# Memory attention over pairs of token tiles, with the softmax scaled before its transposes

## The edit

The attention goes over 8 units of two tiles. The query projection and the value product handle 256 tokens at a time. VectorE multiplies the probabilities by the reciprocal sums in bf16 in SBUF ahead of their transposes. In the value product the values are the standing operand and 256 tokens of mPT stream, so that its result is already transposed; ScalarE copies it from PSUM to omemT, and the transposes of mO and mO itself are gone. mqT and mP now lie in the last 256 columns of omemT and ohgT, which adds a few waits. The tables of times are changed with it, also for other streams.

```diff
-    "M": (0.0, 2.5, 5.0, 6.4, 8.9, 11.4),
+    "M": (0.0, 3.0, 5.4, 7.0, 8.6, 10.0, 16.0, 17.7, 20.3, 22.3),
     "M_at": 4.5,
-    "M_pitch": 14.6,
+    "M_pitch": 28.6,
...
-    mqT = A.new("mqT", [128, 4, 128], BF16)
-    mP = A.new("mP", [128, 4, MEM], BF16)
-    mPT = A.at("mPT", [128, 8, 128], BF16, A.off - 2048)
-    mO = A.new("mO", [128, 512], BF16)
+    mPT = A.new("mPT", [128, 8, 256], BF16)
+    mqT = omemT[:, :, SEQ - 256:SEQ]
+    mP = ohgT[:, :, SEQ - 256:SEQ]
...
# TensorE: query projection
-                        m = e.mm(ps[:, h * 128:(h + 1) * 128], wq[:, k, h * 128:(h + 1) * 128], xnT[:, k, 128 * ti:128 * ti + 128], start=(k == 0), stop=(k == 7))
+                            m = e.mm(ps[:, 256 * hh:256 * hh + 256], wq[:, k, h * 128:(h + 1) * 128], xnT[:, k, 256 * u:256 * u + 256], start=(k == 0), stop=(k == 7))
...
# TensorE: value product, and the transposes of its result
-                        m = e.mm(ps[:, h * 128:(h + 1) * 128], mPT[:, 2 * h + c, :], Vsb[:, c, h * 128:(h + 1) * 128], start=(c == 0), stop=(c == 1))
-                m.then_inc(*m_pe.up("pv", ti))
-            elif s == 5:
-                bank(("act", "M", ti, 5), m_act, "oT", ti)
-                e.wait_ge(m_dve, "O", ti)
-                for h in range(4):
-                    m = e.tr(PSB[mbk["oT", ti]][:, h * 128:(h + 1) * 128], mO[:, h * 128:(h + 1) * 128], ident_bf[:, :])
-                m.then_inc(*m_pe.up("otr", ti))
+                            m = e.mm(ps[:, 256 * hh:256 * hh + 256], Vsb[:, c, h * 128:(h + 1) * 128], mPT[:, 2 * h + c, :], start=(c == 0), stop=(c == 1))
+                    m.then_inc(*m_pe.up("pv", u, p))
...
# VectorE: scaling
-                e.wait_ge(m_pe, "pv", ti)
-                e.tt(mO[:, :].rearrange("p (h d) -> p h d", h=4), PS[mbk["O", ti]][:, :].rearrange("p (h d) -> p h d", h=4), bc_free(mrd[:, ti % 2, :], 128), ALU.mult).then_inc(*m_dve.up("O", ti))
+                for h in range(4):
+                    t = e.ts(mP[:, h, :], mP[:, h, :], mrd[:, ti % 2, h:h + 1], None, ALU.mult)
+                t.then_inc(*m_dve.up("P", ti))
```

More of the change, by code:

```diff
@@ L264 @@
     "period": 28.0,
-    "A": (0.0, 2.0, 6.0, 8.0, 10.0, 12.0, 14.0, 17.5, 21.0, 24.5),
+    "A": (0.0, 2.0, 6.0, 8.0, 10.0, 12.0, 14.0, 17.5, 21.0, 24.4),
     "B": (1.0, 4.0, 10.2, 10.5, 12.5, 14.5),
-    "M": (0.0, 2.5, 5.0, 6.4, 8.9, 11.4),
+    "M": (0.0, 3.0, 5.4, 7.0, 8.6, 10.0, 16.0, 17.7, 20.3, 22.3),
     "M_at": 4.5,
-    "M_pitch": 14.6,
-    "A8": (0.0, 1.2, 3.2, 5.2, 7.2, 9.2, 11.2, 13.2, 15.2, 18.2),
+    "M_pitch": 28.6,
+    "A8": (-0.9, 2.0, 2.5, 3.1, 5.1, 7.1, 9.1, 11.1, 13.1, 16.1),
     "A8_at": -29.4,
-    "K": (-0.2, 3.4, 8.4, 12.4, 16.4),
+    "K": (-0.9, 0.8, 8.4, 15.0, 16.4),
     "K_at": -27.0,
@@ L275 @@
     "a_at": -5.4,
-    "q": (-5.4,),
-    "q_at": -3.0,
-    "G": (0.0, 2.7),
+    "q": (-5.7,),
+    "q_at": -3.1,
+    "G": (0.0, 6.0),
     "G_at": 2.2,
@@ L283 @@
     "H_pitch": 6.5,
-    "k": (0.0, 3.1),
+    "k": (0.0, 1.5),
     "k_at": 124.6,
-    "k_pitch": 5.5,
-    "v": (2.5,),
+    "k_pitch": 5.7,
+    "v": (3.8,),
     "v_at": 186.4,
     "v_pitch": 3.9,
-    "g": (-3.4,),
+    "g": (-2.8,),
     "g_at": 3.6,
-    "ge": (-0.4, 1.6, 5.0, 6.9),
+    "ge": (-0.4, 0.6, 6.8, 7.0),
     "ge_at": 53.7,
-    "h": (0.1,),
+    "h": (-0.9,),
     "h_at": 67.0,
@@ L297 @@
     "he_at": 122.0,
-    "m": (0.4, 4.8, 6.4, 12.4),
+    "m": (0.4, 4.8, 7.0, 14.8),
     "m_at": 176.0,
-    "ve": (-0.8,),
-    "ve_at": 220.0,
+    "ve": (-0.2,),
+    "ve_at": 222.0,
 }
@@ L304 @@
     "pe": {},
-    "act": {'B': {1: 1.9, 2: 1.4, 4: 0.1, 0: 0.6, 5: 0.1}, 'M': {4: 0.5}, 'k': {1: 1.7}, 'G': {0: 0.2}},
-    "dve": {'A': {3: 0.9}},
-    "pool": {'B': {3: 0.7}, 'k': {1: 2.6}},
[3 rows of a table added]
 }
@@ L1614, in mix_order @@
                 put(period * (n // 2 + 1) + period / 2 * (n % 2) + t, "B", n, s)
-            for s, t in enumerate(TIMES["M"]):
-                put(TIMES["M_at"] + TIMES["M_pitch"] * n + t, "M", n, s)
-        for stream in "GHkv":
+        for stream in "MGHkv":
             for u in range(8):
@@ L1659, in mix_done @@
         e.wait_ge(h_dve, "o", 15)
-        e.wait_ge(m_act, "oT", 15)
+        e.wait_ge(m_act, "oT", 7, 1)
         e.wait_ge(s_dve, "oms")
@@ L1784, in kv, with mp @@
                     m.then_inc(*m_pe.up("kvo", mt, i))
-        def mp(ti, s):
+        def mp(u, s):
+            ti = 2 * u + (s > 4)
+            t0 = 128 * (s > 4)
             if s == 0:
-                ps = bank(("act", "M", ti, 0), m_act, "q", ti)
-                for h in range(4):
-                    for k in range(8):
-                        e.wait_ge(m_wq, 7)
-                        m = e.mm(ps[:, h * 128:(h + 1) * 128], wq[:, k, h * 128:(h + 1) * 128], xnT[:, k, 128 * ti:128 * ti + 128], start=(k == 0), stop=(k == 7))
-                m.then_inc(*m_pe.up("q", ti))
-            elif s == 1:
-                for p in range(2):
-                    ps = bank(("act", "M", ti, 2), m_act, "E", ti, p)
+                for p in range(2):
+                    ps = bank(("act", "M", u, 0), m_act, "q", u, p)
+                    for hh in range(2):
+                        h = 2 * p + hh
+                        for k in range(8):
+                            e.wait_ge(m_wq, 7)
+                            m = e.mm(ps[:, 256 * hh:256 * hh + 256], wq[:, k, h * 128:(h + 1) * 128], xnT[:, k, 256 * u:256 * u + 256], start=(k == 0), stop=(k == 7))
+                    m.then_inc(*m_pe.up("q", u, p))
+            elif s in (1, 5):
+                for p in range(2):
+                    ps = bank(("act", "M", u, s + 1), m_act, "E", ti, p)
                     e.wait_ge(m_act, "KT", 1)
-                    e.wait_ge(m_act, "q", ti)
+                    e.wait_ge(m_act, "q", u, p)
                     for hh in range(2):
-                        m = e.mm(ps[:, 256 * hh:256 * hh + 256], mqT[:, 2 * p + hh, :], KT[:, 2 * p + hh, :])
+                        m = e.mm(ps[:, 256 * hh:256 * hh + 256], mqT[:, 2 * p + hh, t0:t0 + 128], KT[:, 2 * p + hh, :])
                     m.then_inc(*m_pe.up("s", ti, p))
-            elif s == 3:
-                bank(("act", "M", ti, 3), m_act, "PT", ti)
-                e.wait_ge(m_act, "E", ti, 1)
+            elif s in (4, 8):
+                ti = 2 * u + (s == 8)
+                bank(("act", "M", u, s), m_act, "PT", ti)
+                e.wait_ge(m_dve, "P", ti)
                 for h in range(4):
@@ L1809, in mp @@
                 m.then_inc(*m_pe.up("pt", ti))
[L1810 to L1815, removed]
-                        m = e.mm(ps[:, h * 128:(h + 1) * 128], mPT[:, 2 * h + c, :], Vsb[:, c, h * 128:(h + 1) * 128], start=(c == 0), stop=(c == 1))
-                m.then_inc(*m_pe.up("pv", ti))
-            elif s == 5:
-                bank(("act", "M", ti, 5), m_act, "oT", ti)
-                e.wait_ge(m_dve, "O", ti)
-                for h in range(4):
-                    m = e.tr(PSB[mbk["oT", ti]][:, h * 128:(h + 1) * 128], mO[:, h * 128:(h + 1) * 128], ident_bf[:, :])
-                m.then_inc(*m_pe.up("otr", ti))
+            elif s == 9:
+                for p in range(2):
+                    ps = bank(("act", "M", u, 9), m_act, "oT", u, p)
+                    e.wait_ge(m_dve, "Vsb", 1)
+                    e.wait_ge(m_act, "PT", 2 * u + 1)
+                    for hh in range(2):
+                        h = 2 * p + hh
+                        for c in range(2):
+                            m = e.mm(ps[:, 256 * hh:256 * hh + 256], Vsb[:, c, h * 128:(h + 1) * 128], mPT[:, 2 * h + c, :], start=(c == 0), stop=(c == 1))
+                    m.then_inc(*m_pe.up("pv", u, p))
         def mq(_, s):
@@ L2018, in kv @@
                         e.wait_ge(n_act, "m", "sq", 0)
-                    e.act(mP[:, :, :].rearrange("p h m -> p (h m)"), mxb[ti][:, :], AF.Square, accum_out=mstat[:, 0, ti:ti + 1]).then_inc(*n_act.up("m", "sq", ti))
+                    e.act(mPT[:, 0:4, :].rearrange("p h m -> p (h m)"), mxb[ti][:, :], AF.Square, accum_out=mstat[:, 0, ti:ti + 1]).then_inc(*n_act.up("m", "sq", ti))
                 e.wait_ge(n_act, "m", "sq", 1)
@@ L2033, in kv, with mp @@
                     e.act(kvo[:, i, mt, :], PS[mbk["kvo", mt, i]][:, :], AF.Copy).then_inc(*m_act.up("kvo", mt, i))
-        def mp(ti, s):
+        def mp(u, s):
             if s == 0:
-                if ti > 0:
[L2038 to L2043, removed]
+                if u > 0:
+                    e.wait_ge(m_pe, "s", 2 * u - 1, 1)
+                else:
+                    e.wait_ge(m_pe, "kvo", 1, 1)
+                for p in range(2):
+                    e.wait_ge(m_pe, "q", u, p)
+                    e.act(mqT[:, 2 * p:2 * p + 2, :], two(PS[mbk["q", u, p]], 256), AF.Copy, scale=SQ2).then_inc(*m_act.up("q", u, p))
+            elif s in (2, 6):
+                ti = 2 * u + (s == 6)
+                if ti > 0:
+                    e.wait_ge(m_pe, "pt", ti - 1)
+                else:
```

(30 more changed lines are left out.)

## The program it belongs to

```python
mq = mem_q.reshape(B, T, MEM_HEADS, MEM_HD).astype(F32)
s = jnp.einsum('bthd,bmhd->bhtm', mq, mem_k.astype(F32)) * (MEM_HD ** -0.5)
p = jax.nn.softmax(s, axis=-1)
o_mem = jnp.einsum('bhtm,bmhd->bthd', p, mem_v.astype(F32)).reshape(B, T, MEM_WIDTH).astype(dt)
```

## Baseline

| | before |
|---|---|
| median of 3 runs | 1682.13 us |
| the three runs | 1678.29, 1682.13, 1908.11 us |
| profiled execution | 1679.41 us |
| its span on the slowest core | 1677.9 us |
| TensorE busy | 1483.0 us (88%) |
| VectorE busy | 821.3 us (49%) |
| ScalarE busy | 724.5 us (43%) |
| GpSimd busy | 532.3 us (32%) |
| granted TensorE clock, this core | 0.929 |

### One profiled run, no edit

One profiled execution on the slowest core, in us unless ns is written; L12 is line 12 of the kernel. 1 busy time (PEld: TensorE's weight loads), 2 busy tenths in 40 slices (PEclk: granted clock), 3 DMA queues, 4 the chain that ended last, 5 costly groups with the idle time before them and its releaser, 6 DMA issues.

```text
span 1677.9 us, 28141 instructions; the slowest of 8 cores (1665.1 to 1677.9 us)
## 1 busy us (share of the span) xinstructions
PE 1483.0 (88%) x11550; PEld 928.9 (55%) x11550; DVE 821.3 (49%) x1327; ACT 724.5 (43%) x1408; POOL 532.3 (32%) x564
## 2 busy tenths in 40 slices
PE   4668888889848888888879999999999999999996
PEld 3557777778636666676644444445444444444542
DVE  4657677666723777756542222237631432323421
ACT  2665766676743555666642222236311212112221
POOL 4323343434352423221213333347521112112102
PEclk9788999899868987898889999999999999999998
DMA  8463223333196525431481121024561442432311
GB/s 168 110 115 39 45 39 58 58 58 58 30 172 137 157 76 144 97 57 26 76 179 29 32 45 26 7 58 139 192 227 74 147 142 75 151 113 100 130 61 44
DMA packets 43424, 154.89 MB, mean 92 GB/s; under 512 B 6044, under 2 KB 7264, under 8 KB 42208
## 3 DMA queue, kind: packets, MB, share of 16 engines
q0 software_dynamic: 29840, 106.28, 29.2%
q1 hardware_dynamic: 13456, 46.82, 8.3%
HBM read 187.17 MB, written 36.33 MB: 133 GB/s over the span
## 4 chain that ended last, share of the span: by engine, by line
PE 74%; DVE 11%; ACT 9%; DMA 4%; issue 2%; POOL 1%; POOLq 0%; DVEq 0%; ACTq 0%; SPq 0%
PE psum L106 71%; PE psum L111 3%; ACT glnv L116 2%; ACT L116 2%; DMA wkv<-w_mem_kv 1%; DMA xt<-x_prompt 1%; ACT mP L116 1%; DVE hS L121 1%; DVE hth L158 1%; ACT hln L116 1%; DVE gknT L121 1%; DVE gqnT L133 1%; DVE gVb L121 1%; DMA new_gdn_p<-gS 1%; DVE gTn L138 1%
## 5 line engine op out<-in xcount | busy, mean ns | idle before, releaser
L106 PE MATMUL psum<-hnT,wfi 128*128 128x512 bf16 (+1 forms) x1760 | 315.5, 342 | 1.0 <-DVE hnT L121 0.9
L106 PEld LDWEIGHTS psum<-hnT,wfi 128*128 128x128 bf16 x1760 | 147.7, 98 | 167.0 <-issue 1.6
L106 PE MATMUL psum<-xnT,wgate 128*128 128x512 bf16 (+1 forms) x960 | 190.8, 343 | 0.0
L116 ACT ACTIVATE fth<-psum 128x512 f32<-128x512 f32 x110 | 57.5, 523 | 233.2 <-PE psum L106 229.8
L116 ACT ACTIVATE mgth<-psum 128x512 f32<-128x512 f32 (+1 forms) x120 | 62.1, 523 | 196.2 <-DVE mgterm L133 116.5
L133 DVE SCALAR_TENSOR_TENSOR fs<-fth,psum 128x512 f32<-128x512 f32 x110 | 65.4, 594 | 141.3 <-ACT fth L116 140.4
L106 PEld LDWEIGHTS psum<-xnT,wgate 128*128 128x128 bf16 x960 | 82.9, 98 | 92.2 <-issue 1.6
L106 PE MATMUL psum<-wfoa,actT 128*128 128x512 bf16 (+1 forms) x578 | 130.3, 379 | 0.0
L101 POOL DMA_DIRECT2D wfi<-w_ffn_in_h x88 | 47.1, 535 | 230.9 <-PE psum L106 226.7
L106 PE MATMUL psum<-xnT,wqkv 128*128 128x256 bf16 (+1 forms) x864 | 105.7, 281 | 0.9 <-DVE gkhat L121 0.6
L133 DVE SCALAR_TENSOR_TENSOR mgterm<-mgth,psum 128x512 f32<-128x512 f32 (+1 forms) x80 | 47.5, 594 | 110.8 <-PE psum L106 94.5
(11 more groups left out here) (329 smaller groups left out, 2906.5 us busy)
## 6 DMA issues: line engine op xcount, KB each, us to landing
wfi<-w_ffn_in_h POOLq DMA_DIRECT2D x88, 512.0 KB, 3.9
w_ffn_in_h<-w_ffn_in POOLq DMA_DIRECT2D x22, 512.0 KB, 13.5
xt<-x_prompt SPq DMA_DIRECT2D x16, 512.0 KB, 4.9
oxt<-x_prompt SPq DMA_DIRECT2D x16, 512.0 KB, 3.8
y_prompt<-fyt SPq DMA_DIRECT2D x16, 512.0 KB, 2.6
wgate<-w_in_gates POOLq DMA_DIRECT2D x8, 768.0 KB, 6.7
w_ffn_out_h<-w_ffn_out POOLq DMA_DIRECT2D x22, 256.0 KB, 14.7
wfoa<-w_ffn_out_h POOLq DMA_DIRECT2D x17, 256.0 KB, 4.0
```

What stands on the lines that cost most here:

```text
L106: return self.go(self.h.matmul(out, lhsT=lhsT, rhs=rhs, start=start, stop=stop))
L116: return self.go(self.h.activation(out=out, in_=in_, func=func, **kw))
```

## Expected

It took TensorE, busy 278.5 of 334 us from 526 to 860 us, for the bound: 15.4 us of work and 4 us of wait removed, 5 us of scaling added, -14 us from about 1680 to 1666 us, range 1650 to 1684.

## Measured

Slower: a run takes 0.75% more time than it did.

The changed kernel takes 1693.8 us in the median, where the kernel before took 1682.5 us in the same series; the ratio of the two is 1.0075, with a 95% interval from 1.006 to 1.009, so 12.6 us more. The spans of the cores run from 1675.7 to 1691.3 us, where they ran from 1665.1 to 1677.9 us.

What follows compares the result with a forecast made beforehand.

Steps and rivals of the forecast that it cites:

- 15.4 us of removed TensorE work: TensorE, 526 to 860 us: transposes of the attention output 7.8, query projection 3.6 and value product 4.0 us less.
- 4 us of a removed wait: TensorE's 7.0 us wait for mO goes; 4 us counted, since such waits move to the next late step.
- 5 us of scaling that would show: VectorE's scaling between exp and transposes, 1.4 us per tile: a quarter of 16 x 1.4 us charged, most covered.
- TensorE work that goes away counts nearly in full: Stretch from 526 to 860 us: TensorE is the fullest engine, 278.5 of 334 us, so its removed work shortens the stretch.
- its own condition: In that stretch, removed TensorE work counts only as long as no other engine's step comes later than before.
- The terms for mO: TensorE: 64 transposes of the attention output gone, 7.8 us, and 4 us of the 7.0 us wait for mO.
- The wider products: TensorE, 256 columns at 126 ns: query projection 35.8 to 32.2 us, value product 12.1 to 8.1 us.
- The way to the other side: VectorE's scaling waits for exp, delaying the recurrence's state update: 30 us on the path against 15.4 saved, about 1695 us.
- the chance of 0.88: Whole kernel: chance that its time stays within 2%; gain over 2% 0.08, slower by over 2% 0.04.

## Afterwards

### Why the prediction was wrong

The forecast was 1666 us, 14 us faster, with a range from 1650 to 1684 us; measured were 1693.8 us, outside the range and on the other side. It summed 15.4 us of removed TensorE work, 4 us of a removed wait, and 5 us of scaling that would show.

**The main cause.** The change can be built up in three steps, and only the first gains. Without mO and its transposes, but with single tiles and no normalisation at all, the mixed stage goes from 331.6 to 320.7 us. Putting two tiles together, still without normalisation, takes it to 332.1 us: 11.4 us lost. Scaling the probabilities on VectorE takes it to 341.1 us: 9.0 us lost. The sum is the 9.5 us by which the stage grew. (Stages are from one profiled execution of each kernel. By the ratios of the whole kernels' times the same steps are 7.6 us gained, 8.7 us lost and 11.4 us lost.) The split holds in this order of the steps: on single tiles the same scaling costs 39.7 us. The new order of the other streams has no part in it: with it put back the stage stayed at 342.8 us, and given to the kernel before it left 332.2 us.

**"TensorE work that goes away counts nearly in full" failed.** This is the step that turned the sign. It took the fullest engine for the bound, and its own condition, that no other engine's step comes later than before, did not hold. TensorE stood 56.9 of 331.6 us in waits already, in a loop of in-order engines: the recurrence goes from TensorE through VectorE (its state hS) and ScalarE (hSbf, the state in bf16) back to TensorE. As means over the cores, the attention's own groups of matmuls became 14.6 us cheaper, where 15.4 us were forecast. But the matmuls outside the attention, the same in number and shape, took 9.6 us more in their groups (235.2 to 244.8 us), so that TensorE's busy time fell by only 2.0 us (274.0 to 272.0 us), and its waits rose by 11.5 us (56.9 to 68.4 us). The pairs alone, without any scaling, add 9.6 us of waits and 1.7 us of busy time to single tiles, although the attention's groups are 8.8 us cheaper in them; the scaling adds another 7.0 us of waits and 2.1 us of busy time.

**The terms for mO were too large.** The 7.8 us of the transposes' group were counted in full. With the transposes alone removed (and the values as the standing operand), TensorE's busy time fell by 2.8 us and the stage by 4.0 us, wait included. A group's busy time holds the tail of each burst: here four transposes take 0.4 to 0.6 us, and in 14 of the 16 bursts the next group's matmuls begin before they end (slowest core before). So 7.8 plus 4 us of wait stood in the sum for something worth 4.0 us. That matmuls overlap shows in the sum of the groups' times within the stage, which is more than the engine's busy time (313 against 274 us, means of the cores). The Trainium skill ("Perfetto Trace Analysis", Identifying the Most-Contended Engine) says of matmul busy time that it is not a good measure of how close a kernel is to roofline, because matmuls are pipelined; how close this kernel is, no run here shows.

**The wider products were priced right, and still gained nothing.** 32.2 and 8.1 us were forecast for the query projection and the value product, 29.3 and 8.4 us measured. But the projection in pairs, tried alone, saved 7 us in its own group and lengthened the stage by 3.4 us (in one profiled execution; the kernel's time stayed the same), as the granted clock fell from 0.891 to 0.866 and the waits rose by 2.1 us. The clock was not in the sum at all. In the changed kernel it fell from 0.883 to 0.851 over the stage, which goes with the 9.6 us more for the matmuls outside the attention. How it falls is seen in one stretch of the changed kernel, TensorE's timeline on the slowest core (start, us, instruction, wait before it):

```profile
656.08 1.91 PE L106 MATMUL psum<-xnT,whg 128*128 128x256 bf16 x16
...
671.19 0.38 PE L106 MATMUL psum<-svnm,hkhtS 64*128 64x128 bf16 x4 [2.10 <-ACT ohgT L116]
672.27 0.62 PE L111 MATMUL psum<-identbf,ohgT 128*128 128x128 bf16 x8 [0.69 <-DVE ohgT L127]
...
677.18 0.61 PE L106 MATMUL psum<-hATm,hv 128*128 128x128 bf16 x4 [2.28 <-DVE hATm L121]
...
679.90 0.61 PE L106 MATMUL psum<-hv,hktok 64*128 64x128 bf16 x4
684.88 0.40 PE L106 MATMUL psum<-hqtT,hSbf 128*128 128x64 bf16 x4 [4.38 <-ACT hSbf L116]
685.09 5.31 PE L106 MATMUL psum<-xnT,whg 128*128 128x256 bf16 x24
```

and in windows of it (length, busy time and count of PE, PEld, DVE, ACT and POOL, the granted clock, DMA share, GB/s):

```profile
645.00:660.00 15.00, 14.09 (x131) 10.12 (x130) 11.44 (x20) 7.89 (x14) 5.21 (x5) 0.95 0.51 120
671.00:673.00 2.00, 1.11 (x16) 0.91 (x16) 1.89 (x7) 1.97 (x4) 0.53 (x1) 1.00 0.23 44
673.00:675.00 2.00, 1.51 (x18) 1.10 (x16) 1.83 (x4) 1.97 (x4) 0.92 (x1) 0.70 0.35 145
675.00:690.00 15.00, 8.45 (x60) 6.01 (x61) 12.24 (x22) 6.28 (x15) 5.76 (x4) 0.50 0.34 104
```

Up to 673 us the granted clock is 1.00, and 16 matmuls of 256 columns take 1.91 us, 119 ns each. After TensorE has stood 2.1 us and 0.7 us waiting for exp and for the scaled probabilities, the clock falls, and from 675 to 690 us it is 0.50, the lower of the two levels (1.2 against 2.4 GHz). It is still there behind the next two waits, of 2.3 and 4.4 us: 24 matmuls of 256 columns take 5.31 us, 221 ns each. A wait can therefore be paid twice, once as itself and once in the matmuls behind it. The Trainium skill has the rule in "TensorE: Matmul & The Clock Gate", What's actually happening: a gate lets pulses through by how busy TensorE has been. By that rule waits also slow the matmuls behind them; the trace agrees.

**The scaling came near as work, in part by luck, and was wrong in what it costs.** 21.7 us at most were forecast for the 64 multiplications, at 339 ns each, and 20.5 us measured. But four of them back to back take 0.87 us undisturbed, 13.9 us for all; the other 6.6 us come mostly in three bursts that run together with GpSimd's work (told in the last section). A quarter of the price, 5 us, was to show, and 9.0 us did, of which 7.0 us are TensorE's waits. In the changed kernel they stand where the forecast looked for them: its waits for exp and for the scaled probabilities together rise from 8.4 to 16.2 us (means of the cores). But with the same multiplications moved behind the transposes, which then waited for exp alone, the stage stayed at 340.8 us; the waits for the probabilities were back at 8.5 us, and those for two results of VectorE for the sample rows were longer (svnm 6.5 to 9.4 us, mKcT 3.1 to 5.6 us). So the likely cause is VectorE's time in the order, with the wait falling on whatever comes behind it; that the other place costs the same by chance is not excluded. The link as such does cost where the table leaves no room: single tiles with the scaling in their shorter gap lost 39.7 us (320.7 to 360.4 us), with 47.7 us of TensorE's waits on it. The table of the pairs gives it room; the pairs themselves take 11.4 us.

**The way to the other side came out near the measured time by luck.** The prediction priced a VectorE that waits for exp and so holds up the update of the recurrence at about 1695 us; the kernel took 1693.8 us. But the price came from all of the scaling on the path against all of the saving, and the runs showed 9 us for scaling and 11 us for pairs, which the prediction took for a help. The mechanism was not borne out either: with no wait of VectorE for exp ahead of the multiplications (0.0 in place of 9.9 us) the stage was as long, and TensorE's waits for the recurrence's state did not grow with the scaling (hSbf 8.3 us without, 7.6 us with it; those for another of its tiles, hATm, by 1.7 us). A slowdown of under 2% lay within the chance of 0.88, and the range stopped at 1684 us.

**What stays open.** Why pairs cost 11.4 us without any scaling is known in part. A spread order of the second tile gave 331.4 us in place of 332.1 us, so the bunching isn't it; the query projection in one piece makes at most about 3.4 us. The other 8 us lie in the rest, mainly the value product and its copies once per pair, which wasn't tried alone. Nor were single tiles with a longer gap between exp and transposes, which could give the scaling room without pairs. In the trace of pairs without scaling the waits moved from exp (16.8 to 6.2 us) to others. TensorE's longest waits on core 2, from 526 to 850 us in single tiles without scaling:

```profile
PE psum L111 <- ACT mP L116: 16.8, 11, 3.7
PE psum L106 <- DVE hATm L121: 10.5, 6, 3.0
...
PE psum L106 <- ACT mKcT L116: 2.4, 3, 1.9
...
PE psum L106 <- ACT hSbf L116: 1.5, 2, 1.3
...
PE psum L106 <- DVE svnm L127: 1.1, 4, 0.6
```

and from 526 to 862 us in pairs without scaling:

```profile
PE psum L106 <- ACT hSbf L116: 9.7, 5, 4.0
PE psum L106 <- ACT mKcT L116: 9.3, 5, 4.5
PE psum L106 <- DVE svnm L127: 6.9, 4, 4.6
PE psum L111 <- ACT ohgT L116: 6.2, 5, 3.0
```

The recurrence's state (hSbf) and the sample rows (mKcT, svnm) come late, by 20.9 us in these three rows together, and the longest single waits are 4 us and more; other waits became shorter, so that all together rose by 9.6 us (means of the cores). Which stream waits also hangs on the table of the others: in the changed kernel with their old times the wait on ScalarE's mKcT was 3.0 in place of 9.3 us, yet that on svnm 10.6 in place of 6.4 us and that on the scaled probabilities 15.6 in place of 11.7 us, and the stage was no shorter. What delays each of them was not isolated.

### What to carry to other kernels

In a stage where several in-order engines interleave streams, price a change by what it does to the waits of each engine and not by the fullest engine's busy time: here the attention's matmul groups became 14.6 us cheaper and the stage 9.5 us longer. Wider matmuls in fewer, larger steps can lose more to waits and a lower clock than their columns save, so try one product at a time. Work moved ahead of a transpose onto an in-order engine that also serves other streams cost 9 us here in both places that were tried, and much more (40 us) where the order left it no gap.

### What the runs showed that I had not expected

The scalings have a long tail. Minimum, median and maximum of the 64 in the changed kernel:

```profile
L127 DVE TENSOR_SCALAR ohgT<-ohgT,mrd x64: 273/281/2625, 545.1 to 854.5; 128x256 bf16<-128x256 bf16 x64
```

Sixteen bursts of four make up the 20.5 us. Undisturbed, a burst takes 0.87 us, together 13.9 us; of the other 6.6 us 6.2 us fall into three bursts of 3.53, 2.54 and 2.71 us, and each of these three runs together with large operations of GpSimd. VectorE's and GpSimd's timelines of the changed kernel around the third, and around one that ran nearly free, slowest core:

```profile
644.66 0.18 DVE L153 RECIPROCAL mrd<-mden 128x4 f32<-128x4 f32 x1 [2.17 <-ACT ohgT L116]
644.87 2.71 DVE L127 TENSOR_SCALAR ohgT<-ohgT,mrd 128x256 bf16<-128x256 bf16 x4
...
671.29 0.92 DVE L127 TENSOR_SCALAR ohgT<-ohgT,mrd 128x256 bf16<-128x256 bf16 x4
```

```profile
642.90 2.34 POOL L121 TENSOR_TENSOR hktT<-hkk,hth 128x1024 bf16<-128x1024 f32 x1 [5.82 <-ACT hth L116]
645.20 1.90 POOL L121 TENSOR_TENSOR s0f<-s0f,heGlH 128x1024 f32<-128x1024 f32 x1
...
669.63 1.90 POOL L121 TENSOR_TENSOR s0f<-s0f,heGlH 128x1024 f32<-128x1024 f32 x1 [2.24 <-DMA s0f<-state_hgrn]
```

Four scalings that began under GpSimd's work took 2.71 us, until 647.6 us, just after GpSimd's second operation ended at 647.1 us; four at 671.29 us, when GpSimd's was nearly over, took 0.92 us. By the Trainium skill ("SBUF — State Buffer", Who interferes with whom) VectorE and GpSimd share a pair of SBUF ports, and a tensor_scalar in a two-port mode is blocked for the whole of a GpSimd instruction that began first. The trace agrees in both stretches, as far as its spans go; it does not name the mode that the scalings ran in. The scaling of mO from PSUM, which the change replaced, took 690 to 692 ns each of its 16 times and had no such tail, so the tail came with the move from PSUM to SBUF. What it costs the stage was not tried alone.
